# A decoder layer on eight cores: where the float32r splits of the weights stand, and three weight units in plain float32

## What was changed

Four things are changed.

1. Three more units are whole: G 1, G 3 and D 10. For G 1 and G 3 the second half of the activations (`late_whole`, 128 x 264) is made in plain float32 by POOL, early, from `x_raw`; DVE waits for it ahead of K1 0, and PE ahead of G 1. D 10 multiplies `a_raw` by `raw` in four products of 64 rows, two for each f, and the first two start when the first half of `a_raw` is there.
2. `SPLIT_WITH` is gone. Up to G 5 and from WO 3 on `split_ahead` gives what it gave; between G 5 and WO 1 it is new: the bound stays at G 7 until V2 1, so no split of a full unit stands there; WO 2 is the bound in BH 0 and BA 0 (all done by then), U 0 in BH 1, BA 1 and WO 0, U 2 from WO 2 on. `EXTRA_HI` is moved by a unit since G 1 needs no `w_hi`.
3. BH 0, BH 1, WO 0 and WO 2 are split by quarters (`QUARTERS`): in V1 0, V1 1, V2 0 and V2 1, behind each of the four reads of z, ACT makes a quarter of `w_hi` and DVE a quarter of `w_lo`.
4. Two small ones: the four copies to `qpad` of each of three groups become one, and `keep_warm(2, 2)` ahead of the fold goes.

```diff
-EXTRA_HI = {HI_AFTER_PAST: 3, HI_AFTER_PAST + 1: 4, HI_AFTER_PV: 5}
+EXTRA_HI = {HI_AFTER_PAST: 3, HI_AFTER_PAST + 2: 4, HI_AFTER_PV: 5}
+WHOLE = (("G", 1), ("G", 3), ("D", PAIRS - 1))
 def whole_weights(n):
-    return UNITS[n][0] in VALUES + ("BA",) or UNITS[n][0] in ("WO", "U") and UNITS[n][1] % 2 == 1
+    name, i = UNITS[n]
+    return name in VALUES + ("BA",) or name in ("WO", "U") and i % 2 == 1 or (name, i) in WHOLE
...
-SPLIT_WITH = {AT["G", 6]: AT["BH", 0], AT["G", 7]: AT["BH", 1], AT["V1", 0]: AT["BH", 1], AT["V1", 1]: AT["WO", 0],
-              AT["V2", 0]: AT["WO", 0], AT["V2", 1]: AT["WO", 2], AT["BH", 0]: AT["WO", 2], AT["BA", 0]: AT["U", 0],
-              AT["BH", 1]: AT["U", 2], AT["BA", 1]: AT["U", 2], AT["WO", 0]: AT["U", 2], AT["WO", 2]: AT["U", 2],
-              AT["WO", 1]: AT["U", 2]}
+QUARTERS = {AT["V1", 0]: AT["BH", 0], AT["V1", 1]: AT["BH", 1], AT["V2", 0]: AT["WO", 0], AT["V2", 1]: AT["WO", 2]}
 def split_ahead(n):
-    if n in SPLIT_WITH:
-        return SPLIT_WITH[n]
+    if n < AT["BH", 0]:
+        return min(n + (2 if n < HI_AFTER_PAST - 2 else 3), AT["G", 7])
+    if n < AT["WO", 3]:
+        return AT["WO", 2] if n < AT["BH", 1] else AT["U", 0] if n < AT["WO", 2] else AT["U", 2]
...
     # POOL
+            pool.wait_ge(x_split, KC)
+            pool.tensor_tensor(late_whole[:, :, :], x_raw[:, 4:, Q0:], along(p("pre")[:, 4:], QN), ALU.mult).then_inc(xq_whole, 1)
             pool.wait_ge(lines_ready, 1)
...
     # ACT, behind each read of z
+                            to, cols = QUARTERS[n], slice(512 * k, 512 * k + 512)
+                            if k == 0:
+                                act.wait_ge(landed[SLOT[to]], 16 * SLOT_USE[to])
+                                act.wait_ge(unit_done, done(HI_BEFORE[to]))
+                            tell(act.activation(w_hi[HI[to]][:, cols], raw[SLOT[to]][:, cols], ACT.Copy),
+                                 hi_done if k == 3 else quarter_hi)
+                            highs[0] = to + 1
...
     # DVE
+                if n == AT["K1", 0]:
+                    dve.wait_ge(xq_whole, 1)
...
-                    for t in range(HH):
-                        run(dve.tensor_copy(qpad[g][:, t, :, 0:QJ - 1], residues(src[:, t, HALO:])[:, :, ::-1]))
+                    run(dve.tensor_copy(qpad[g][:, :, :, 0:QJ - 1], src[:, :, HALO:].rearrange("p t (u r) -> p t r u", r=RES)[:, :, :, ::-1]))
...
+                            if k == 3:
+                                low_part(to, cols)
+                            else:
+                                dve.wait_ge(quarter_hi, 3 * (m // 4) + k + 1)
+                                run(dve.tensor_tensor(w_lo[SLOT[to]][:, cols], raw[SLOT[to]][:, cols],
+                                                      w_hi[HI[to]][:, cols].bitcast(F32), ALU.subtract))
...
     # PE, down_unit
+                if i == PAIRS - 1:
+                    for f in range(2):
+                        pe.wait_ge(a_ready, 2 * i + f + 1)
+                        for half in range(2):
+                            at = 1024 * f + 512 * half
+                            ins = pe.matmul(ps[0:OWN, 6 + half, :], a_raw[i % 2][:, f, :], raw[SLOT[n]][:, at:at + 512],
+                                            start=False, stop=f == 1, skip_group_check=True)
+                            if f == 1:
+                                ins.then_inc(half_done, 1)
+                    return
...
-            keep_warm(2, 2)
```

More of the change, by code:

```diff
@@ L181 @@
 HI, HI_BEFORE, _ = slot_plan(BASE_HI, EXTRA_HI, whole_weights)
-SPLIT_WITH = {AT["G", 6]: AT["BH", 0], AT["G", 7]: AT["BH", 1], AT["V1", 0]: AT["BH", 1], AT["V1", 1]: AT["WO", 0],
-              AT["V2", 0]: AT["WO", 0], AT["V2", 1]: AT["WO", 2], AT["BH", 0]: AT["WO", 2], AT["BA", 0]: AT["U", 0],
-              AT["BH", 1]: AT["U", 2], AT["BA", 1]: AT["U", 2], AT["WO", 0]: AT["U", 2], AT["WO", 2]: AT["U", 2],
-              AT["WO", 1]: AT["U", 2]}
+QUARTERS = {AT["V1", 0]: AT["BH", 0], AT["V1", 1]: AT["BH", 1], AT["V2", 0]: AT["WO", 0], AT["V2", 1]: AT["WO", 2]}
 def split_ahead(n):
-    if n in SPLIT_WITH:
-        return SPLIT_WITH[n]
+    if n < AT["BH", 0]:
+        return min(n + (2 if n < HI_AFTER_PAST - 2 else 3), AT["G", 7])
+    if n < AT["WO", 3]:
+        return AT["WO", 2] if n < AT["BH", 1] else AT["U", 0] if n < AT["WO", 2] else AT["U", 2]
     if n >= AT["U", 2 * PAIRS - 2] and n < AT["D", PAIRS - 1 - DOWN_LAG]:
         return AT["D", PAIRS - 2]
[L196 to L199, removed]
+    return min(N_UNITS - 1, n + 5)
 KT_AFTER = {AT["I", 1] + t: t for t in range(4)}
@@ L396, in build @@
         piece_hi, piece_lo = sem("piece_hi"), sem("piece_lo")
+        quarter_hi, xq_whole = sem("quarter_hi"), sem("xq_whole")
         par_landed, con_landed, xres_landed, rel_landed, norms_landed = (
@@ L680, in _ @@
                         tell(ins, gelu_done) if j else run(ins)
-                if n in DOWN_AFTER:
+                if DOWN_AFTER.get(n, PAIRS - 1) < PAIRS - 1:
                     u = DOWN_AFTER[n]
@@ L918, in _ @@
                                                    p("pre")[:, 4 * half + k:4 * half + k + 1], None, ALU.mult), z_read[1])
+                            to, cols = QUARTERS[n], slice(512 * k, 512 * k + 512)
+                            if k == 3:
[4 more added lines that the diff above has]
+                                                      w_hi[HI[to]][:, cols].bitcast(F32), ALU.subtract))
+                            lows[0] = to + 1
                 if n == AT["V2", 1]:
@@ L1176, in query_unit @@
                         src, cols = ya, slice(RES - HALO, QR)
+                    elif name == "G":
+                        pe.wait_ge(xq_whole, 1)
+                        src = late_whole
                     else:
@@ L1202, in down_unit @@
                         a = a_hl[i % DOWN_LAG][:, f, :]
-                        opens, closes = i == 0 and f == 0, i == PAIRS - 1 and f == 1
+                        opens = i == 0 and f == 0
                         hi, lo = weights(n, 2, f, slice(512 * half, 512 * half + 512))
@@ L1208, in down_unit @@
                         if not opens:
-                            ins = pe.matmul(ps[:, 6 + half, :], a, hi, start=False, stop=closes, skip_group_check=True)
-                    if i == PAIRS - 1:
-                        ins.then_inc(half_done, 1)
-                if i < PAIRS - 1:
-                    ins.then_inc(unit_done, 1)
+                            ins = pe.matmul(ps[:, 6 + half, :], a, hi, start=False, stop=False, skip_group_check=True)
+                ins.then_inc(unit_done, 1)
             def turn(dst, src, tiles):
```

## The program it belongs to

```python
h = rms_norm(x, pre_mix_norm)
attn_cols, hg_cols, gate_cols = split(h @ w_in)          # 1024 x 8704
y_attn = attention_branch(attn_cols, rel_bias)           # 3 groups of heads, dilations 1, 4, 16
y_hgrn = hgrn2_branch(hg_cols, lbs, hgrn_norm)
gates  = sigmoid(gate_cols).reshape(.., 2, 1024)
merged = gates[0] * (y_attn @ w_branch_attn) + gates[1] * (y_hgrn @ w_branch_hgrn)
x = x + rms_norm(merged @ w_out, post_mix_norm)
h = rms_norm(x, pre_ffn_norm)
u = h @ w_up                                             # 1024 x 5632
c = conv_b + sum_j conv_w[j] * shifted(u, j)             # causal, 3 taps
x = x + rms_norm((gelu(c_gate) * c_val) @ w_down, post_ffn_norm)
```

## The kernel as it stood

| | |
|---|---|
| median of 3 runs | 403.73 us (400.71 to 404.43) |
| the profiled execution | 401.75 us |
| its span, on the slowest core (core 5) | 399.9 us |
| spans of the 8 cores | 395.4 to 399.9 us |
| PE busy | 359.7 us (90%) |
| DVE busy | 267.1 us (67%) |
| ACT busy | 181.2 us (45%) |
| read from HBM | 86.31 MB a core, 217 GB/s over the span |

### One profiled run, no edit

How to read it: one execution, slowest core, us unless ns; L and a number is a source line. 1 busy time by engine, 2 the same in 40 slices (tenths; PEclk the granted TensorE clock), 3 DMA queues, 4 the chain that set the end, 5 groups by cost and what they waited for, 6 DMA issues and landing times.

```text
span 399.9 us, 5502 instructions; the slowest of 8 cores (395.4 to 399.9 us)
## 1 busy us (share of the span) xinstructions
PE 359.7 (90%) x2144; PEld 248.9 (62%) x2144; DVE 267.1 (67%) x350; ACT 181.2 (45%) x207; POOL 15.8 (4%) x29
## 2 busy tenths in 40 slices
PE   6999997999999999898695899954999999999953
PEld 2787996788688787785453889422344455455530
DVE  3684999662694478789884252624265999999963
ACT  2870374520512253549944334201136767567631
POOL 0001170000000100000000000200000000000000
PEclk9999999999998999999989799995999999999998
DMA  6993069621435996989959053895978999997000
GB/s 165 268 307 137 22 168 218 223 107 43 152 121 185 301 333 238 338 281 345 293 187 308 34 180 138 209 300 208 307 291 302 328 329 336 335 350 284 0 0 26
DMA packets 14313, 86.95 MB, mean 217 GB/s; under 512 B 1880, under 2 KB 2008, under 8 KB 4816
## 3 DMA queue, kind: packets, MB, share of 16 engines
q1 hardware_dynamic: 13088, 83.56, 63.3%
q0 software_dynamic: 1056, 2.95, 3.7%
q10 hardware_dynamic: 144, 0.10, 0.1%
HBM read 86.31 MB, written 0.28 MB: 217 GB/s over the span
## 4 chain that ended last, share of the span: by engine, by line
PE 68%; DVE 17%; DMA 6%; ACT 6%; issue 2%; DVEq 0%; ACTq 0%
PE ps L1017 13%; PE ps L1018 13%; PE ps L1019 13%; PE ps L1181 10%; DMA raw<-in_stream 6%; DVE w_lo L712 6%; PE ps L1138 4%; ACT w_hi L544 3%; PE ps L1147 3%; PE ps L1081 2%; PE ps L1074 2%; PE ps L1207 1%; PE ps L1209 1%; PE ps L1258 1%; PE ps L1217 1%
## 5 line engine op out<-in xcount | busy, mean ns | idle before, releaser
L712 DVE TENSOR_TENSOR w_lo<-raw,w_hi 128x2048 fp32r<-128x2048 f32 x54 | 123.8, 2292 | 32.5 <-ACT w_hi L544 31.2
L544 ACT ACTIVATE w_hi<-raw 128x2048 fp32r<-128x2048 f32 x54 | 103.4, 1915 | 51.6 <-DMA raw<-in_stream 29.8
L1017 PE MATMUL ps<-w_hi,act_hi 128*66 128x512 f32 x124 | 52.7, 425 | 5.6 <-DVE w_lo L712 4.6
L1018 PE MATMUL ps<-w_lo,act_hi 128*66 128x512 f32 x124 | 50.3, 406 | 0.0
L1019 PE MATMUL ps<-w_hi,act_lo 128*66 128x512 f32 x124 | 50.1, 404 | 0.0
L1017 PE MATMUL ps<-xw_hi,w_hi 128*128 128x512 f32 (+1 forms) x128 | 47.7, 373 | 0.0
L1018 PE MATMUL ps<-xw_lo,w_hi 128*128 128x512 f32 (+1 forms) x128 | 46.9, 367 | 0.0
L1019 PE MATMUL ps<-xw_hi,w_lo 128*128 128x512 f32 (+1 forms) x128 | 46.8, 366 | 0.0
L1181 PE MATMUL ps<-raw,late_whole 128*66 128x512 f32 x104 | 46.6, 592 | 0.0
L1017 PEld LDWEIGHTS ps<-w_hi,act_hi 128*66 128x66 f32 x124 | 17.6, 142 | 18.5 <-DVE w_lo L712 5.1
L1017 PE MATMUL ps<-w_hi,xw_hi 128*128 128x256 f32 (+1 forms) x96 | 27.3, 285 | 1.4 <-DVE HF L821 1.4
(11 more groups left out here) (197 smaller groups left out, 474.3 us busy)
## 6 DMA issues: line engine op xcount, KB each, us to landing
raw<-in_stream SPq DMA_DIRECT2D x73, 1024.0 KB, 8.3
x_raw<-in_xT SPq DMA_DIRECT2D x8, 256.0 KB, 7.3
x_tok<-in_xt SPq DMA_DIRECT2D x1, 2048.0 KB, 15.0
raw<-in_stream SPq DMA_DIRECT2D x4, 256.0 KB, 7.2
raw<-in_stream SPq DMA_DIRECT2D x2, 512.0 KB, 10.5
table<-lines_scratch POOLq DMA_DIRECT2D x8, 128.0 KB, 8.7
table<-lines_scratch POOLq DMA_DIRECT2D x4, 194.0 KB, 7.8
con<-in_consts SPq DMA_DIRECT2D x1, 338.5 KB, 11.3
```

Of the source, the lines that this page charges most:

```text
L544: tell(act.activation(w_hi[HI[n]][:, :], raw[SLOT[n]][:, :], ACT.Copy), hi_done)
L712: tell(dve.tensor_tensor(w_lo[SLOT[n]][:, cols], raw[SLOT[n]][:, cols], w_hi[HI[n]][:, cols].bitcast(F32), ALU.subtract), lo_done)
L1017: pe.matmul(dst, w[0], m[0], start=first and i == 0, stop=False)
L1018: pe.matmul(dst, w[0], m[1], start=False, stop=False)
```

## A guess before measuring

PE bounds the kernel, standing still at gates, values and merge, each stop slowing its clock. Terms sum to -26.5: core 5's span 399.9 to 373.4, slowest core 375, 376.9 with 1.85 around it, median 2.0 above: 378.9 us, range 374 to 387.

## On the chip

Change in run time: -6.0%.

The changed kernel takes 378.61 us (median of 4 runs, 377.52 to 380.40), the kernel before beside it 404.08 (4 runs, of which the slowest, 415.9, was in the slower state that some executions of any kernel fall into and is left out of the ratio, as such runs are left out of the ratios and mean spans below). The ratio is 0.940, 95% interval 0.933 to 0.947: 6.0% faster. The forecast was 378.9. The profiled execution took 377.52 us; its spans are 372.7 to 375.7 us, core 5's 374.9. All rows of after are of core 5, so that they stand beside those of before; only the page is that of the slowest core.

A forecast was written before the change was run, and what follows sets the result against it.

The forecast's parts named there:

- Copies to qpad: Between PE's transpose and scores: one copy of 256 elements in place of four, -0.6 us, bounds 0 and -0.8.
- Gates: Gate units, G 1 and G 3 whole: PE's waits for ACT and DVE and the slow clock behind go, -4.5 us.
- Values: V1 and V2: PE's 5.7 us wait for z and the slow clock behind it go, -8.0 us; quarters cost 0.
- The rival that they starve PE: V1 and V2's 16 steps: quarters stop PE in each step, the stage's 28.2 us double, 407 us; chance 0.02.
- Merge: Ahead of the merge's second transpose: PE's 9.9 us wait for `m_a` and the slow clock go, -12.1 us.
- The rival that the wait is only replaced at the merge: Merge: U 0 or x2 lands later, so 5 to 7 us are given back, 385 us; chance 0.12.
- Feed-forward: U and D units: loads slower than PE live on their lead; ACT's waits cost +1 us, bounds 0 and +5.
- The rival of the loads: Feed-forward: the loads take over, late units cost +4 to +7 us, 384 us; chance 0.15.
- Tail: D 10 to the end: D 10 whole ends sooner and the fold follows without `keep_warm`, -2.3 us; clock's fall at 0.
- its last step: Slowest of eight cores: one whose clock fell in the tail, span 375 us in place of core 5's 373.4.

The follow-up runs named there:

- the last four kernels: The changed kernel with gates undone (ratio 0.958), splits in one piece (0.973), D 10 split (0.945), or dummy products back ahead of the fold (0.951).

## Afterwards

### Why the prediction was right, and where not

**Copies to qpad**, -0.6: the wait ahead of the scores went from 1.37 to 0.79 us.

**Gates**, -4.5: with the copies V1 began 5.36 us sooner on core 5 (213.45 to 208.09), 5.1 predicted. The waits went and with them the clock's fall. Shown also by undoing it. What the prediction had no reason to look at is that alone this part would have given less, 2.7 us on the slowest core and 4.0 on the mean.

**Values**, -8.0: 34.62 to 27.34 on core 5, -7.3. The quarters were costed at nothing. The stage is 7.3 us shorter and not 8.0, and the missing 0.7 is what they cost: a unit of four steps takes 7.23 us (ACT's first reads at 209.28 and 216.51) where it took 7.06, ACT and DVE being late at one z of each (ACT's second at 210.48, right behind its quarter). The rival that they starve PE is out, and its opposite holds: without them the stage is 36.2.

**Merge**, -12.1: from the end of V2's weighing to U 0 45.30 to 33.03, -12.3. U 0 landed as told (ACT's split began at 246.88 behind the transposed half), the second transposition at 252.68 followed at once, `h2` waited for x2 until 257.93, 5.31 us of DVE's time:

```profile
257.93 1.22 DVE L964 TENSOR_TENSOR h<-x,w_pre 66x1024 f32<-66x1024 f32 x1 [5.31 <-DMA x<-in_xq]
```

x2 landed at 257.8, 18.9 us after its own issue where the prediction had taken 20.8. That is 20.8 after U 0's issue at 237.0 (the prediction's T), not 22.7, and so the norm's 0.4 of waiting wasn't there. The prediction also had DVE at the norm 5.1 us behind x2, at T + 27.8; the product with x2 (1.22) and U 2's split (2.29) make 3.7 with their handovers. The rival that the wait is only replaced at the merge is out.

**Feed-forward**, +1: nothing. From U 0 to the last transposed u core 5 took 84.0 us before (293.37 to 377.37) and 83.96 after (268.46 to 352.42). U 4 to D 9 landed 3.1 us apart (27 units in 83.6 us), D 9 at 344.50, 3.5 us ahead of ACT's split; the prediction had 3.18 and 3.1. The rival of the loads is out.

**Tail**, -2.3: this is the term that was mis-sized. On core 5 it brought 0.3 (13.71 to 13.45 us from the last u to the fold, and +0.1 behind it). Two things were wrong. D 10 was worth 0.1 to 0.2 and not 0.6. And I took the clock's fall as not coming, on the row that shows 1.00 up to 389.52 with 4.2 us of idle time in it. That row was core 5's luck: on three of the eight cores of before the clock was down for 6.8 us in this very stretch, and it took 2.1 longer, behind waits of much the same length (2.43 and 1.34 us on core 3, 2.43 and 1.72 on core 5). Core 3 of before:

```profile
374.89:390.69 15.80, 12.02 (x41) 7.16 (x39) 9.74 (x15) 3.82 (x6) 0.00 (x0) 0.78 0.00 0
```

The kernel with dummy products ahead of D 9 shows the fall's price apart from everything else: 1.5 us. The prediction let it in by its last step, 375 for the slowest of eight in place of 373.4, and the spans came out at 372.7 to 375.7. The sentence on the Trainium skill there (TensorE: Matmul & The Clock Gate, Why this matters for your kernels) was waved away on one core's row; behind idle time of 2.4 us the half rate came on 7 of 8 cores, so the page's advice to avoid such gaps holds. What I had made of it for the fold did not come: the fold took 2.0 us and not 3.4, and it was D 9 and D 10 that ran slow.

**The sum.** By core 5: -0.6 - 4.5 - 8.0 - 12.1 + 1 - 2.3 = -26.5 was predicted, 399.94 to 374.86 = -25.1 came. The missing 1.4 is tail 2.2, values 0.7, against feed-forward 1.0, merge 0.2 and gates 0.3. That the times of the slowest cores agree within 0.3 us owes something to chance: the terms were read on the core with the longest wait at the merge, 9.91 where the mean is 8.0, and the mean span fell by 23.3 us only.

### What to carry to other kernels

Put a split, copy or cast where its data have long landed and in pieces no longer than the slack of one step of the loop it stands in: in quarters the work cost 0.7 us here, and in pieces of 2.3 us it cost 11 us more. Price a removed wait with the next landing in mind: by the mean span the gates gave 4.0 us alone and 5.0 with the waits behind them gone. Use the slower matrix product that needs no preparation in the place where the engine would stand still, not in the last place, and read a term on all cores before you trust one row of the clock.

### What the runs showed of the hardware

**Behind the same wait the clock falls on some cores only.** With the same 2.43 us of idle time ahead of D 9, the granted clock fell on 7 of 8 cores of the changed kernel in both of its profiles (on core 3 both times not), and in the kernel with D 10 split on 3 of 8, on one of them at no cost, since its next wait took it up. The kernels with the merge undone, with the splits in one piece and with the gates undone end just as the changed kernel does, with a wait of 2.3 to 2.5 us at the same place; there it fell on 2, 3 and 3 of 8. So the length of the wait alone doesn't decide it, and what does is not shown. A profile of one core can't tell, and what dummy products ahead of D 9 bring (1.5 us on a core where the clock fell, nothing where it didn't) depends on it.

**A third level of the clock.** On the chip of the last four kernels, where the kernel before takes 408 us, the granted clock was neither 1.2 nor 2.4 GHz in long stretches of the merge and feed-forward, but 0.81 of full speed, with PE busy and no wait ahead of it. The kernel with D 10 split, core 5, three of its stretches:

```profile
252.90:268.10 15.20, 15.08 (x39) 6.20 (x40) 6.95 (x10) 3.67 (x6) 0.57 (x1) 0.81 1.01 356
268.10:284.90 16.80, 15.88 (x61) 7.51 (x60) 9.36 (x13) 7.07 (x8) 0.55 (x1) 1.00 0.96 311
284.90:300.10 15.20, 15.20 (x49) 6.83 (x48) 11.07 (x19) 10.47 (x13) 0.00 (x0) 0.81 0.95 291
```

Cores 0 and 1, 2 and 3, 4 and 5, 6 and 7 had it in the same stretches, pair by pair. From V2's last weighing to the last u the kernel with D 10 split took 125.5 us on this chip where the changed kernel took 117.1 and 117.0 elsewhere with the same code there. None of the ten other profiles has it. The Trainium skill (TensorE: Matmul & The Clock Gate, Seeing it yourself) tells of a peak-current limiter at 13/16 of the clock, 1.95 GHz, and advises to budget that for dense products on all cores. The level agrees with the 0.81 here. The page has it come over a whole die and stay while the load lasts; here it came in stretches of 4 to 19 us, pair of cores by pair, and as a budget it would have been wrong for the ten other profiles. Why this chip alone shows it stays open.
